# Moving the trigger of input loads, the place of a weight request, and the engines of a last scaling in a two-layer hybrid encoder on eight cores

**Profiler page.** One profiled execution on the slowest core, in us unless ns is written; L12 is line 12 of the kernel. 1 busy time (PEld: TensorE's weight loads), 2 busy tenths in 40 slices (PEclk: granted clock), 3 DMA queues, 4 the chain that ended last, 5 costly groups with the idle time before them and its releaser, 6 DMA issues.

```text
span 2688.7 us, 41142 instructions; the slowest of 8 cores (2663.3 to 2688.7 us)
## 1 busy us (share of the span) xinstructions
PE 2536.4 (94%) x14838; PEld 1238.2 (46%) x15104; DVE 1084.5 (40%) x1615; ACT 1035.1 (38%) x1390; POOL 278.9 (10%) x342
## 2 busy tenths in 40 slices
PE   3889999989999999999988999999999999999998
PEld 1435556544444444444433455565444444444443
DVE  2554433544444413132264443444444452322326
ACT  2467776662223410101244677756322252011012
POOL 2411000000001210000130100000000020000002
PEclk9999999999999999999989999999999999999998
DMA  9204321202234443433331010121133333222214
GB/s 213 47 16 68 58 40 21 64 13 36 42 49 122 64 82 52 71 63 63 87 111 29 16 17 18 25 60 24 20 43 44 60 98 55 37 36 39 47 24 126
DMA packets 66517, 148.02 MB, mean 55 GB/s; under 512 B 6592, under 2 KB 19456, under 8 KB 64272
## 3 DMA queue, kind: packets, MB, share of 16 engines
q0 software_dynamic: 55712, 99.76, 23.7%
q1 hardware_dynamic: 10608, 45.61, 5.0%
HBM read 228.12 MB, written 16.97 MB: 91 GB/s over the span
## 4 chain that ended last, share of the span: by engine, by line
PE 89%; issue 3%; DMA 3%; DVE 3%; ACT 2%; DVEq 0%; POOL 0%; ACTq 0%; POOLq 0%
PE ps L381 73%; PE ps L379 16%; DMA sb_WS<-wada 1%; DMA sb_WS<-win 1%; DVE sb_OS L410 1%; ACT sb_RD L391 1%; ACT sb_PT L391 1%; DVE sb_XT L400 0%; DVE sb_W L404 0%; DVE sb_RD L395 0%; DVE sb_W L410 0%; ACT sb_HT L391 0%; DMA sb_WS<-wfi 0%; DVE sb_TMPF L400 0%; ACT sb_TMPF L391 0%
## 5 line engine op out<-in xcount | busy, mean ns | idle before, releaser
L381 PE MATMUL ps<-sb_HT,sb_WS 128*128 128x512 bf16 (+1 forms) x5634 | 1320.2, 383 | 38.1 <-DMA sb_WS<-win 8.8
L381 PEld LDWEIGHTS ps<-sb_HT,sb_WS 128*128 128x128 bf16 (+1 forms) x5760 | 551.3, 99 | 700.2 <-issue 94.9
L391 ACT ACTIVATE sb_TMPF<-ps 128x512 f32<-128x512 f32 x388 | 231.3, 597 | 1150.7 <-PE ps L381 1148.9
L391 ACT ACTIVATE sb_PT<-ps 128x1024 bf16<-128x1024 f32 (+1 forms) x494 | 485.0, 987 | 291.5 <-PE ps L379 285.9
L381 PE MATMUL ps<-sb_W,sb_WS 128*128 128x512 bf16 x1879 | 426.7, 387 | 3.0 <-DVE sb_W L395 0.7
L395 DVE TENSOR_TENSOR sb_W<-ps,sb_TMPF 128x512 bf16<-128x512 f32 x176 | 121.3, 691 | 485.1 <-PE ps L381 472.8
L379 PE MATMUL ps<-sb_PT,sb_W 128*128 128x512 bf16 (+4 forms) x1167 | 270.2, 335 | 41.9 <-ACT sb_PT L391 18.9
L381 PEld LDWEIGHTS ps<-sb_W,sb_WS 128*128 128x128 bf16 x1920 | 190.4, 99 | 235.7 <-issue 39.1
L400 DVE SCALAR_TENSOR_TENSOR sb_XT<-ps,sb_modT,sb_XT 128x512 f32<-128x512 f32 x256 | 187.0, 749 | 163.1 <-PE ps L381 160.8
L379 PE MATMUL ps<-sb_W 128*128 128x512 bf16 (+7 forms) x1194 | 250.6, 336 | 0.5
L410 DVE CAST sb_W<-ps 128x512 bf16<-128x512 f32 (+1 forms) x176 | 121.3, 690 | 250.9 <-PE ps L381 235.6
(11 more groups left out here) (57 smaller groups left out, 1215.8 us busy)
## 6 DMA issues: line engine op xcount, KB each, us to landing
sb_WS<-wada POOLq DMA_DIRECT2D x48, 512.0 KB, 8.9
sb_WS<-wfi POOLq DMA_DIRECT2D x44, 512.0 KB, 5.6
sb_WS<-wmg POOLq DMA_DIRECT2D x48, 384.0 KB, 5.5
sb_XT<-x SPq DMA_DIRECT2D x8, 2048.0 KB, 18.7
sb_WS<-win POOLq DMA_DIRECT2D x60, 256.0 KB, 4.4
sb_WS<-wfo POOLq DMA_DIRECT2D x24, 512.0 KB, 5.5
xs<-sb_XT SPq DMA_DIRECT2D x4, 2048.0 KB, 6.7
sb_XT<-xs SPq DMA_DIRECT2D x4, 2048.0 KB, 16.6
```

The costliest lines, as they stand in the source:

```text
L381: r = e.matmul(o, lhsT=l, rhs=rr, start=st, stop=sp)
L391: return P.op("act", lambda e, o=out, i=in_, f=func, kw=kw: e.activation(out=o, in_=i, func=f, **kw), reads=reads, writes=writes)
```

**Timings so far.**

| what | value |
|---|---|
| time before, median | 2682.86 us |
| profiled execution, its own time | 2690.28 us |
| its span on the slowest core (core 6) | 2688.7 us |
| spans of the 8 cores | 2663.3 to 2688.7 us |
| TensorE busy | 2536.4 us, 94% of the span |
| VectorE, ScalarE, GpSimd busy | 1084.5, 1035.1, 278.9 us |
| chain that ended last | PE 89%, issue 3%, DMA 3%, DVE 3%, ACT 2% |
| two DMA waits on it by line | sb_WS<-wada 1%, sb_WS<-win 1% |

**Computes.**

```python
def rms_norm(x, g):
    xf = x.astype(jnp.float32)
    y = xf * lax.rsqrt(jnp.mean(xf * xf, axis=-1, keepdims=True) + EPS)
    return (y * g.astype(jnp.float32)).astype(x.dtype)
...
    cond = jax.nn.silu(c)                                                   # (B, D)
    for l in range(DEPTH):
        mod = jnp.einsum('bd,de->be', cond, w_ada[l]) + b_ada[l]            # (B, 6D)
        sh_m, sc_m, g_m, sh_f, sc_f, g_f = jnp.split(mod, 6, axis=-1)
        h = modulate(rms_norm(x, norm_mix_g[l]), sh_m, sc_m)
        x = x + g_m[:, None, :] * hybrid_mixer(h, w_in[l], b_forget[l], sinks[l], rel_bias[l],
                                               w_branch[l], w_out[l])
        h = modulate(rms_norm(x, norm_ffn_g[l]), sh_f, sc_f)
        x = x + g_f[:, None, :] * swiglu(h, w_ffn_in[l], w_ffn_out[l])
    return rms_norm(x, final_norm_g)
```

**Patch.** Three places. At the start, the loads of x's groups 1 to 3 are released by the landing of mixer A's fifth weight unit (of six) in place of the eighth modulation unit, and the norm of group 1 is put behind the sixth unit of group 0 (behind the fourth before). At the end of layer 0, a_begin of layer 1 is called in front of the last group's squares, and these squares are all on ScalarE. At the end of layer 1, the last group's eighth square moves from GpSimd to ScalarE; three of its eight chunks are multiplied by the norm's gain on ScalarE in front of Ln and Exp, and by the inverse root on GpSimd, the five others stay on VectorE; the order of the chunks in every last scaling changes.

```diff
@@ -468,10 +468,10 @@
         used = []
         for c in range(NCH):
             i = next_rot("pt", 8)
-            if c % 2 == 0 or eng == "act":
+            if c % 2 == 0 or eng == "act" or eng == "late" and c == NCH - 1:
                 act(PT[:, i, :], XT[g][:, c, :], AF.Square, [xt[c][g]], [ptb[i]])
             else:
-                tt(PT[:, i, :], XT[g][:, c, :], XT[g][:, c, :], ALU.mult, [xt[c][g]], [ptb[i]], eng=eng)
+                tt(PT[:, i, :], XT[g][:, c, :], XT[g][:, c, :], ALU.mult, [xt[c][g]], [ptb[i]], eng="pool" if eng == "late" else eng)
             used.append(i)
         return used
 
@@ -492,6 +492,7 @@
         ri = g % 2
         for c in range(NCH):
             if dst is not None:
+                c = [3, 0, 4, 5, 1, 6, 7, 2][c]
                 dst(c, g, ri)
                 continue
             ti = next_rot("tmp", 4)
@@ -1031,19 +1032,18 @@
         ada_block(0, jb)
         if jb == 2:
             norm_rs(0, sq)
-        if jb == 7:
-            after = Buf()
-            after.last_write = wsb[jb % NS].last_write
-            for g in range(1, NG):
-                xload(g, x_d, [after])
     mixv = lambda l: (gsc[:, l, 0:8], modT[:, l, 0:8], [modp[l][0]])
     ffnv = lambda l: (gsc[:, l, 8:16], modT[:, l, 24:32], [modp[l][2]])
     pro = a_begin(0)
+    after = Buf()
+    after.last_write = pro[4][2].last_write
+    for g in range(1, NG):
+        xload(g, x_d, [after])
     norm_scale(0, *mixv(0), pool=True)
     for g in range(NG):
         if g + 1 < NG:
             sq = norm_sq(g + 1)
-        a_group(pro, g, 3 if g == 0 else 1 if g + 1 < NG else None,
+        a_group(pro, g, 5 if g == 0 else 1 if g + 1 < NG else None,
                 lambda g=g, sq=sq: norm_fin(g + 1, sq, *mixv(0), pool=True))
     set_begin(0, True, setbufs[0] + flat(mg) + flat(at))
     const_vecs()
@@ -1073,11 +1073,13 @@
                     out_group(wos, nj, ATv, atb, g, (l, 40),
                               None if prev is None else lambda prev=prev: norm_fin(prev[0], prev[1], *mixv(l + 1)))
                     P.dma("sp", lambda e, g=g: e.dma_start(out=xs_d[g], in_=XTf[g]), xsd[g], reads=xtg(g))
-                    prev = (g, norm_sq(g))
+                    if g == NG - 1:
+                        state["pro"] = a_begin(l + 1)
+                    prev = (g, norm_sq(g, "pool" if g + 1 < NG else "act"))
                 state["last"] = prev
             ffn(l, True, mid, tail)
             switch_bufs(flat([xtg(g) for g in range(1, NG)]), flat(ot))
-            pro = a_begin(l + 1)
+            pro = state["pro"]
             a_group(pro, 0)
             norm_fin(state["last"][0], state["last"][1], *mixv(l + 1))
             for g in range(1, NG):
@@ -1085,8 +1087,11 @@
             set_begin(0, True, setbufs[0] + flat(mg) + flat(at))
         else:
             def fin_dst(c, g, ri):
-                stt(XT[g][:, c, :], XT[g][:, c, :], gfin[:, c:c + 1], RS[:, ri, :], ALU.mult, ALU.mult,
-                    [rsb[ri], cb], [xt[c][g]])
+                if g == NG - 1 and c < 3:
+                    tt(XT[g][:, c, :], XT[g][:, c, :], RS[:, ri, :], ALU.mult, [rsb[ri]], [xt[c][g]], eng="pool")
+                else:
+                    stt(XT[g][:, c, :], XT[g][:, c, :], gfin[:, c:c + 1], RS[:, ri, :], ALU.mult, ALU.mult,
+                        [rsb[ri], cb], [xt[c][g]])
                 P.dma("sp", lambda e, c=c, g=g: e.dma_start(out=out_d[g][:, c * GS:(c + 1) * GS], in_=XT[g][:, c, :]),
                       outbs[c], reads=[xt[c][g]])
 
@@ -1095,8 +1100,11 @@
                 for g in range(NG):
                     out_group(wos, nj, ATv, atb, g, (l, 40),
                               None if prev is None else lambda prev=prev: norm_fin(prev[0], prev[1], gfin, None, [cb], fin_dst))
-                    prev = (g, norm_sq(g))
-                norm_fin(prev[0], prev[1], gfin, None, [cb], fin_dst)
+                    prev = (g, norm_sq(g, "pool" if g + 1 < NG else "late"))
+                for c in range(3):
+                    act(XT[NG - 1][:, c, :], XT[NG - 1][:, c, :], AF.Copy, [cb], [xt[c][NG - 1]], scale=gfin[:, c:c + 1])
+                norm_rs(*prev)
+                norm_scale(prev[0], gfin, None, [cb], fin_dst)
             ffn(l, False, mid, tail)
 
     if order is not None:
```

**After the run.** Run time stayed within half a per cent, down by 0.29%.

The changed kernel takes 2675.97 us (median of nine runs) where the kernel before takes 2682.86 us on the same chip: ratio 0.9971, 95% interval 0.9960 to 0.9982, some 7 us or 0.29% faster. Three of the nine runs after and one of the nine before were in a slower state, in which the cores of one die show a lower granted clock; the ratio compares the others. The profiled execution took 2675.02 us; its cores spanned 2654.1 to 2673.4 us.

What follows compares the result with a forecast made beforehand. TensorE, busy 94% of the span, was taken to set the time, so only closing its holes pays. Terms of about -9 (end of layer 0), -4 (start) and 0 (end) gave 2683 - 13 = 2670 us, range 2664 to 2677.

Steps and rivals of the forecast that it cites:

- two other terms: Start of the kernel, about -4 us, and its end, about 0.
- End of layer 0: Layer 0's end: weight units asked for earlier remove a 7.8 us hole and some 1.3 us of slow matmuls, about -9 us.
- Start: Kernel start: x held back lets mixer A's units land sooner, until group 1's chain becomes the limit; about -4 us.
- what was said of it: Start: with x held back, A's units land near 50 and group 0's projection ends near 60.
- The step that failed: Start: matmuls with ones for group 2 should start near 75 where they start at 78.89, about -4 us.
- The landing: Start: x's group 1 lands near 59, not before its squares at 57.51.
- the chain of squares, Ln, Exp and scaling: Start: some 14 us from first square to last scaled chunk; it becomes the limit.
- End: Kernel end: last square 0.5 us sooner, Ln 1.4 us later, scaling 4.7 us in place of 5.39; about 0.
- The failing step: Last scaling: five chunks on VectorE beside GpSimd take 4.7 us, from 3.75 for four, in place of 5.39.
- The copies on ScalarE ahead of Ln: Kernel end: three copies of 0.65 us delay Ln by 1.4 us; the last square ends 0.5 us sooner.

**Why the prediction was right, and which of its terms were off.**

The kernel was forecast at 2670 us, within 2664 to 2677, and measured 2676: 6.9 us faster in place of 13. The main cause of the gain is the end of layer 0, where TensorE no longer waits for weights: that stretch became 10.1 us shorter, the end of the kernel gave 2.8 us of it back, and the start gave nothing. The forecast had this place right. Its two other terms were both too kind, by some 4 and 3 us; that the time still fell into the range, 1 us from its upper end, rests on the width of the range and not on these terms.

**End of layer 0: forecast -9 us, measured -10.1 us (55.25 to 45.16 us for the stretch from the first matmul of layer 1's A projection to its first attention step).** This is the whole gain, and more. Before, GpSimd issued four weight requests of layer 1's A projection only behind its last square, which waited for the last residual update; TensorE waited for the units, 8.1 us in the mean of the eight cores (6.0 to 11.8), and then ran its next matmuls at 0.45 us each, with a granted clock of 0.50 (of 2.4 GHz, so the lower of its two levels, 1.2 GHz) after a wait in which it was idle. With only this part of the change the kernel was 11.7 us faster than before (2661.12 against 2672.81 us on one chip); with only the requests moved and the squares left on GpSimd the stretch was just as short, 44.5 us, so the place of the requests in GpSimd's queue is the cause. The forecast had the mechanism and the size: it said that the requests would go out some 2 to 10 us earlier, and counted from the projection's first matmul they went out 3 to 13 us earlier on the cores read. Moving the requests is enough by itself; whether moving only the squares to ScalarE is enough too was not run.

**Start: forecast -4 us, measured -0.1 us.** Holding x's groups 1 to 3 back did what was said of it: mixer A's last two units landed 9.7 and 7.9 us after their requests on the core read, where it took 22.3 and 27.1 us before, and TensorE no longer waited for them. But the first square of group 1 came 3.0 us later (16.9 us behind the last modulation unit, 13.9 before), and the time from its Ln to the next group's matmuls with ones fell by 2.9 us only (16.3 to 13.4 us): a wait for weights was turned into a wait for x of the same size. The step that failed is that the matmuls with ones for group 2 start near 75; they started at 78.7 on the core read, and at 78.1 in the mean of the eight cores, where it was 77.7 before (the 78.89 that the forecast set out from was that of one late core). The landing was forecast well: the first square of group 1 came at 59.3 in the mean, 60.6 on the core read, where 59 was assumed. What was priced too low is what follows the chain of squares, Ln, Exp and scaling: from the last scaled chunk on TensorE had ten more matmuls to do, which took 4.07 us, 0.41 each, where the eight behind them took 0.24 each; the forecast left about 2 us. TensorE had been idle for 5.1 us before the first chunk: the granted clock was 0.53 from 70 to 79 us, near the lower level, and 1.00 behind it. Releasing group 1 early, and the other groups late, brought these squares forward by 3.2 us but the start by 0.8 us at most, since the matmuls with ones then waited for group 0's sixth unit.

**End: forecast 0, measured +2.8 us (12.55 to 15.31 us from the last residual update to the end).** The failing step is that five chunks on VectorE beside GpSimd take 4.7 us. That came from one timeline row that merges four operations, 3.75 us taken as 0.94 each; it held one operation of 1.76 us beside a GpSimd product and three of 0.74 us alone, which start 0.67 us apart. In the changed kernel VectorE's three operations beside GpSimd took 1.71 to 1.75 us each and the two behind them 0.74, and the scaling of the eight chunks took 6.47 us, from the first start to the last end on either engine, in place of 5.39. That is as if the two engines took turns: three times 1.04 (a GpSimd square of this size in the same kernel) plus 0.67, and twice 0.67, make 6.47. This sum is an estimate; no run shows the turns one by one. The Trainium skill, "SBUF — State Buffer", section "Who interferes with whom", says that a VectorE instruction with two SBUF inputs contends with a GpSimd instruction that reads SBUF. This case's trace agrees: 1.71 us against 0.74 alone. With GpSimd's products put on VectorE the scaling took 5.20 us and the whole last stretch 2.2 us less. The copies on ScalarE ahead of Ln cost 0.6 us, less than the 0.9 us forecast (1.4 later, less 0.5 sooner). Behind the last scaled chunk 1.1 us more went by than before (4.89 against 3.75 us); two stores are left to issue there where one was before. With GpSimd's products on VectorE and the order of the stores as changed one is left again, and it was 3.88 us. But single cores lie between 2.6 and 6.4 us, so that the second store is the cause is not shown.

**What to carry to other kernels.**

Where an engine's queue both issues loads and computes, look for what the compute instruction in front of a request waits for: one reordering there gave the whole gain, and the other two places together cost some 3 us. Before holding one stream back so that another lands sooner, follow the held stream to its first use; at the start of this kernel the two waits had the same size and the trade gave nothing. Price a second engine's help from a row in which both engines work at once, instruction by instruction, not from the mean of a merged row.

**What the runs showed that was not expected.**

A VectorE product of two SBUF operands took 1.71 us beside a GpSimd product and 0.74 us without it; two engines scaled eight chunks in 6.47 us, VectorE alone in 5.20 us (three of them multiplied by the gain on ScalarE ahead in both). The loads of x on the sync queue, 2 MB each, held up the weight units of GpSimd's queue: time to landing of mixer A's last two weight units at the start, after the change (core 0) and before it (core 6):

```profile
DMA to landing us min/median/max: 7.9/8.8/9.7
```

```profile
DMA to landing us min/median/max: 22.3/24.7/27.1
```

It was 24.7 us in the median beside the three loads of x and 8.8 us when x was held back. With one load of x released early and two held back the two units took 16.0 and 14.3 us (means of eight cores), so the time grows with the loads beside them.
